# Prompt attention in a hybrid decoder step: two score banks in turn, next scores ahead of this step's transpositions, no constant products

**Trace summary.** How to read it: one execution, slowest core, us unless ns; L and a number is a source line. 1 busy time by engine, 2 the same in 40 slices (tenths; PEclk the granted TensorE clock), 3 DMA queues, 4 the chain that set the end, 5 groups by cost and what they waited for, 6 DMA issues and landing times. The chain is left out here.

```text
span 2243.1 us, 40135 instructions
## 1 busy us (share of the span) xinstructions
PE 2048.9 (91%) x16901; PEld 1849.7 (82%) x16901; DVE 928.2 (41%) x1458; ACT 806.6 (36%) x1491; POOL 678.0 (30%) x364
## 2 busy tenths in 40 slices
PE   4998897898799999999989988969969999999997
PEld 4997664686789999999989865648759899999996
DVE  5422534533344343355435055354332533334555
ACT  4433323435243222233354332344531432223434
POOL 0341101531223334344323211044203234334431
PEclk8998886889799999999999978868969999999999
DMA  4231002334212223232043110042422122222311
GB/s 162 76 66 40 7 5 88 144 115 137 75 53 76 76 81 107 75 105 79 29 127 90 31 31 1 25 156 103 148 80 92 50 76 76 95 92 75 108 66 41
DMA packets 178785, 177.19 MB, mean 79 GB/s; under 512 B 51098, under 2 KB 159298, under 8 KB 174368
## 3 DMA queue, kind: packets, MB, share of 16 engines
q1 hardware_dynamic: 171364, 132.58, 19.3%
q0 software_dynamic: 7168, 41.95, 5.2%
q10 hardware_dynamic: 100, 0.46, 0.1%
HBM read 166.11 MB, written 8.86 MB: 78 GB/s over the span
## 5 line engine op out<-in xcount | busy, mean ns | idle before, releaser
L315 POOL TENSOR_TENSOR w_low<-ring,w_high 128x1024 fp32r<-128x1024 f32 x120 | 290.6, 2422 | 608.0 <-ACT w_high L311 488.2
L311 ACT ACTIVATE w_high<-ring 128x1024 fp32r<-128x1024 f32 x166 | 175.2, 1056 | 480.4 <-PE ps L334 395.8
L334 PE MATMUL ps<-x_high,w_high 128*128 128x272 f32 x1408 | 291.9, 289 | 0.0
L334 PE MATMUL ps<-x_low,w_high 128*128 128x272 f32 x1408 | 289.5, 287 | 0.0
L334 PE MATMUL ps<-x_high,w_low 128*128 128x272 f32 x1408 | 288.5, 287 | 0.0
L2599 PE MATMUL ps<-hidden_part,w_high 128*128 128x272 f32 x1408 | 235.7, 289 | 3.8 <-DVE xT L2871 3.8
L334 PEld LDWEIGHTS ps<-x_low,w_high 128*128 128x128 f32 x1408 | 221.0, 188 | 0.0
L334 PEld LDWEIGHTS ps<-x_high,w_low 128*128 128x128 f32 x1408 | 220.4, 188 | 0.0
L334 PEld LDWEIGHTS ps<-x_high,w_high 128*128 128x128 f32 x1408 | 219.8, 188 | 0.0
L2599 PEld LDWEIGHTS ps<-hidden_part,w_high 128*128 128x128 f32 x1408 | 199.6, 189 | 5.1 <-DVE xT L2871 3.9
L2836 DVE TENSOR_SCALAR arena<-arena,parb 128x560 f32<-128x560 f32 x44 | 84.4, 1918 | 255.8 <-ACT arena L2726 255.8
(11 more groups left out here) (435 smaller groups left out, 3880.9 us busy)
## 6 DMA issues: line engine op xcount, KB each, us to landing
ring<-in_ffn_w_up SPq DMA_DIRECT2D x44, 1024.0 KB, 5.4
ring<-in_ffn_w_down SPq DMA_DIRECT2D x20, 1024.0 KB, 5.1
ring<-in_w_in SPq DMA_DIRECT2D x18, 1024.0 KB, 5.3
ring<-in_w_out SPq DMA_DIRECT2D x8, 1024.0 KB, 5.3
ring<-in_ple_w_gate SPq DMA_DIRECT2D x8, 1024.0 KB, 5.3
big<-in_state_ssm SPq DMA_DIRECT2D x16, 256.0 KB, 4.3
out_ssm_sample<-big SPq DMA_DIRECT2D x4, 1024.0 KB
arena<-in_x_prompt SPq DMA_DIRECT2D x1, 2048.0 KB
```

The lines of the kernel that those rows point to most:

```text
L311: act.activation(wh[:, i % 2], ring[:, n % RING, :, c0:c0 + P], ACT.Copy).then_inc(s_high, 1)
L315: pool.tensor_tensor(low[:, i % 2], ring[:, n % RING, :, c0:c0 + P], wh[:, i % 2].bitcast(F32), ALU.subtract).then_inc(s_low, 1)
L334: last = pe.matmul(ps[:, b + h, 0:HALF], w[:, i % 2, k, :], x[:, k, h * HALF:(h + 1) * HALF], start=(k == 0 and x is x_high and w is wh), ...
```

**Starting point.**

| what | us |
|---|---|
| median of three runs | 2256.13 |
| profiled execution, its time | 2244.91 |
| its span | 2243.1 |
| TensorE busy | 2048.9 (91%) |
| VectorE busy | 928.2 (41%) |
| ScalarE busy | 806.6 (36%) |
| GpSimd busy | 678.0 (30%) |
| attention stage, first scores to last value products, layer 0 | 242.2 to 377.0 |
| the same, layer 1 | 1333.1 to 1469.2 |

**Task.**

```python
def block(inp):
    ql, qr, qp = inp
    s = jnp.einsum("bqhr,bkr->bhqk", ql, kv) + jnp.einsum("bqhd,bkd->bhqk", qr, kr)
    s = s.astype(jnp.float32) * MLA_SCALE
    s = jnp.where(k_pos[None, None, None, :] <= qp[None, None, :, None], s, -jnp.inf)
    p = jax.nn.softmax(s, axis=-1).astype(kv.dtype)
    return jnp.einsum("bhqk,bkr->bqhr", p, kv)
```

**Modification.** There are still two banks, but each belongs to the even or the odd steps, and a step's transpositions go into the bank that held its own scores. In TensorE's order the scores of step i+1 stand ahead of the transpositions of step i; on VectorE the maximum of step i+1 stands ahead of the normalisation of step i; on ScalarE the exponential of step i+1 stands ahead of the copy of step i. Scores of step i wait for the copy of step i-2 instead of the exponential of step i-1. The copy of a tile's latents moves from the exponential to the copy of probabilities. The constant products go.

```diff
+            def step_bank(i):
+                return B_M + i % 2
...
                     def scores(i):
-                        if i:
-                            e.wait_ge(s_p, i)
+                        if i >= 2:
+                            e.wait_ge(s_ptk, i - 1)
...
-                            dst = ps[:, B_M, j * nk:(j + 1) * nk]
+                            dst = ps[:, step_bank(i), j * nk:(j + 1) * nk]
...
-                    def keep_running(bank, n):
-
-                        for _ in range(n):
-                            pe.matmul(ps[:, bank, 0:256], ident, C("sel")[:, 0:256], start=True, stop=True)
-
                     def probs_across(i):
-                        if i:
-                            e.wait_ge(s_ptk, i)
-                        keep_running(B_M + 1, 3)
                         e.wait_ge(s_pn, i + 1)
                         for k in range(step_cols(i) // P):
-                            last = pe.transpose(ps[:, B_M + 1, k * P:(k + 1) * P], Pp[:, i % 2, k * P:(k + 1) * P], ident)
+                            last = pe.transpose(ps[:, step_bank(i), k * P:(k + 1) * P], Pp[:, i % 2, k * P:(k + 1) * P],
+                                                ident)
...
                     outputs(1)
+                    scores(1)
                     probs_across(0)
-                    scores(1)
                     latents(0)
                     tokens_and_scores(3)
+                    scores(2)
                     probs_across(1)
-                    scores(2)
                     latents(1)
...
                         if b % 2 == 0:
+                            scores(7 + b // 2)
                             probs_across(6 + b // 2)
-                            scores(7 + b // 2)
...
                     step_max(0)
                     output(1)
                     next_state(1)
+                    step_max(1)
                     step_normed(0)
                     decayed_scores(2)
-                    step_max(1)
                     weighted_tokens(3)
+                    step_max(2)
                     step_normed(1)
-                    step_max(2)
...
-                    step_normed(5)
-                    for i in range(6, 9):
+                    for i in range(6, 10):
                         step_max(i)
-                        step_normed(i)
-                    step_max(9)
+                        step_normed(i - 1)
                     e.wait_ge(s_dck, 1)
                     updated(0)
+                    step_max(10)
                     step_normed(9)
-                    step_max(10)
...
-                        if i - 1 in LAST_OF:
-                            latents_kept(LAST_OF[i - 1], i - 1)
...
                     def probs_kept(i):
                         qt, hs = steps[i]
+                        if i - 1 in LAST_OF:
+                            latents_kept(LAST_OF[i - 1], i - 1)
                         e.wait_ge(s_pt, i + 1)
...
                     new_keys()
+                    step_exps(1)
                     probs_kept(0)
-                    step_exps(1)
                     ssd_tile(3)
+                    step_exps(2)
                     probs_kept(1)
-                    step_exps(2)
```

More of the change, by code:

```diff
@@ L1102, in _ @@
                     outputs(1)
+                    scores(1)
                     probs_across(0)
-                    scores(1)
                     latents(0)
                     tokens_and_scores(3)
+                    scores(2)
                     probs_across(1)
-                    scores(2)
                     latents(1)
                     outputs(2)
+                    scores(3)
                     probs_across(2)
-                    scores(3)
                     latents(2)
                     tokens_and_scores(4)
+                    scores(4)
                     probs_across(3)
-                    scores(4)
                     latents(3)
                     outputs(3)
+                    scores(5)
                     probs_across(4)
-                    scores(5)
                     latents(4)
@@ L1125, in _ @@
                     states_across(0)
+                    scores(6)
                     probs_across(5)
-                    scores(6)
                     latents(5)
@@ L1309, in step_max @@
                         nk, s0, n = P * (qt + 1), 4 * qt + hs[0], len(hs)
-                        S3 = ps[:, B_M, 0:n * nk].rearrange("p (h k) -> p h k", h=n)
+                        S3 = ps[:, step_bank(i), 0:n * nk].rearrange("p (h k) -> p h k", h=n)
                         e.wait_ge(s_s, i + 1)
@@ L1358, in _ @@
                     next_state(1)
+                    step_max(1)
                     step_normed(0)
                     decayed_scores(2)
-                    step_max(1)
                     weighted_tokens(3)
+                    step_max(2)
                     step_normed(1)
-                    step_max(2)
                     output(2)
                     next_state(2)
+                    step_max(3)
                     step_normed(2)
                     decayed_scores(3)
-                    step_max(3)
                     weighted_tokens(4)
+                    step_max(4)
                     step_normed(3)
-                    step_max(4)
                     output(3)
                     next_state(3)
+                    step_max(5)
                     step_normed(4)
@@ L1377, in _ @@
                     decay_spread()
-                    step_max(5)
                     gated(0)
-                    step_normed(5)
-                    for i in range(6, 9):
+                    for i in range(6, 10):
                         step_max(i)
-                        step_normed(i)
-                    step_max(9)
+                        step_normed(i - 1)
                     e.wait_ge(s_dck, 1)
                     updated(0)
+                    step_max(10)
                     step_normed(9)
-                    step_max(10)
                     updated(1)
@@ L1520, in step_exps @@
                         if n == 1:
-                            act.activation(Pp[:, i % 2, 0:nk], ps[:, B_M, 0:nk], ACT.Exp, bias=stat[:, 1, s0:s0 + 1],
+                            act.activation(Pp[:, i % 2, 0:nk], ps[:, step_bank(i), 0:nk], ACT.Exp, bias=stat[:, 1, s0:s0 + 1],
                                            scale=SCALE_MLA, accum_out=stat[:, 2, s0:s0 + 1]).then_inc(s_p, 1)
                         else:
-                            act.activation(Pp[:, i % 2, 0:n * nk], ps[:, B_M, 0:n * nk], ACT.Exp, scale=SCALE_MLA
+                            act.activation(Pp[:, i % 2, 0:n * nk], ps[:, step_bank(i), 0:n * nk], ACT.Exp, scale=SCALE_MLA
                                            ).then_inc(s_p, 1)
-                        if i - 1 in LAST_OF:
-                            latents_kept(LAST_OF[i - 1], i - 1)
                     def latents_kept(qt, i):
@@ L1540, in probs_kept @@
                             e.wait_ge(s_pv, i - 1)
-                        act.activation(PTs[:, i % 2, 0:step_cols(i)], ps[:, B_M + 1, 0:step_cols(i)], ACT.Copy
+                        act.activation(PTs[:, i % 2, 0:step_cols(i)], ps[:, step_bank(i), 0:step_cols(i)], ACT.Copy
                                        ).then_inc(s_ptk, 1)
@@ L1567, in _ @@
                     new_keys()
+                    step_exps(1)
                     probs_kept(0)
-                    step_exps(1)
                     ssd_tile(3)
+                    step_exps(2)
                     probs_kept(1)
-                    step_exps(2)
+                    step_exps(3)
                     probs_kept(2)
-                    step_exps(3)
                     ssd_tile(4)
+                    step_exps(4)
                     probs_kept(3)
-                    step_exps(4)
+                    step_exps(5)
                     probs_kept(4)
-                    step_exps(5)
                     final_state()
                     state_kept(0)
+                    step_exps(6)
                     probs_kept(5)
-                    step_exps(6)
                     state_kept(1)
+                    step_exps(7)
                     probs_kept(6)
                     squares(0)
-                    step_exps(7)
                     state_kept(2)
                     state_kept(3)
+                    step_exps(8)
                     probs_kept(7)
-                    step_exps(8)
                     state_kept(4)
                     factors(0)
+                    step_exps(9)
                     probs_kept(8)
-                    step_exps(9)
                     state_kept(5)
                     state_kept(6)
+                    step_exps(10)
                     probs_kept(9)
-                    step_exps(10)
                     state_kept(7)
```

**Predicted.** The prediction took TensorE to bound the attention stage: 5 us lost in all as new waits outweigh removed calls, plus 10 us from a lower clock, gave 2271 us, range 2244 to 2300.

**Effect.** New time over old: 1.0188, so slower.

The changed kernel takes 2294.48 us (median of 4 runs, 2292.55 to 2294.93) against 2253.51 us (4 runs, 2248.82 to 2260.27): a ratio of 1.0188, 95% interval 1.0157 to 1.0218 (the ratios given here differ slightly from the quotients of the medians). It is 41 us slower.

The account below looks back on a forecast made before the run.

Parts of the forecast that it names:

- TensorE bounds the stage: Attention stage, about 135 us in each of two layers: TensorE is the engine never far behind, almost without gaps in later steps.
- the change opens a wait in every step but the last: Attention stage: VectorE takes the maximum of step i+1 before normalising step i, leaving TensorE nothing before step i's transpositions.
- a step of one head: Attention stage: TensorE stands still about 2.0 us where the constant products' call cost 1.46 us at most.
- the steps of several heads: Attention stage: passes over 512 columns, 3.7 us, plus 0.6 us for the copy: 4.3 against 3.3 us.
- calls and waits together would lose 2 us a layer: Attention stage: constant-product calls removed against new waits added, summed by step to 2 us a layer lost, 5 us in all.
- the stage's mean clock falls by a tenth or less: Attention stage: some 15 us more gaps a layer lower the clock; 95 us of products 5 us longer a layer, 10 in all.
- the low clock where TensorE has gaps: Attention stage before the change: granted clock read as 0.57 where TensorE had gaps, 0.97 where constant-product calls filled them.
- The way to the other side: Attention stage: clock holds, 20 us of calls go, waits are half the sum, giving 2238 us; chance of faster 0.16.

**Why the direction was right and the size was not.**

The forecast was 2271 us, 15 us slower; measured were 2294.48 us, 41 us slower, near the upper end of the range. The kernel became slower because the constant products were taken out, and with them the clock. TensorE's granted clock in the attention stage fell from 0.77 to 0.65, and the products that both kernels share went from 102.1 to 125.7 us in layer 0, which is all of that stage's growth from 134.8 to 158.0 us: the calls that went were made up for by longer waits. With three constant products a step put back into the new order the kernel took 2244.65 us, a ratio of 0.9992 (0.9962 to 1.0022) to the kernel before; with them taken out of the old order alone it took 2270.90 us at a clock of 0.64. So about 20 of the 41 us come with the removal in either order. The rest comes only where the new order lacks the products, since its waits are then longer than those of the old order.

- That TensorE bounds the stage, and that the change opens a wait in every step but the last, held. The wait was put at 2.0 us for a step of one head and measured 1.78 to 2.33 us, but for 2.95 us in step 4, where VectorE's multiplication took 1.59 us instead of 0.42 beside a GpSimd operation of 4.01 us; the steps of several heads were put at 4.3 us with the copy and measured 4.32, 4.87 and 3.50 us.
- That calls and waits together would lose 2 us a layer was near: they went from 32.7 to 32.3 us in layer 0 and from 33.8 to 32.7 in layer 1, so they lost nothing. Being near was partly luck, since the prediction's own figures do not give 2: three steps of several heads at 1.0 us and seven of one head at 0.5 us, less 1.5 us for the last, are about 5 us a layer.
- The step that failed is the estimate "that the stage's mean clock falls by a tenth or less, which makes some 95 us of products 5 us longer a layer". Its mechanism was right and its size was not: the clock fell by 0.12, and the products got 23.6 us longer in layer 0 and 20.7 in layer 1. The arithmetic was off even by its own numbers: from a mean of 0.77, a fall of a tenth of full speed makes 95 us of products 95 x 0.77 / 0.67 - 95 = 14 us longer, and a fall of a tenth of the mean itself 11 us. I had read the clock of two stretches and not the mean of the stage, and took a small figure without working it out. With 20 us or so a layer for 5, the sum would have come out near 2300 us.
- The prediction also put the low clock where TensorE has gaps. In the kernel before, the wait of 3.13 us ahead of step 4's transpositions was still granted 0.97; the 14.92 us of products behind it, without a gap, were granted 0.55, and the 14.73 us after those 1.00 (stretch, its length, TensorE's busy time, then weight loads, VectorE, ScalarE, GpSimd; granted clock; transfers):

```profile
299.21:302.35 3.14, 0.01 (x2) 0.01 (x1) 3.06 (x4) 0.00 (x0) 2.86 (x1) 0.97 0.00 0
302.35:317.27 14.92, 14.92 (x59) 10.38 (x59) 4.45 (x9) 3.05 (x7) 0.00 (x0) 0.55 0.06 18
317.27:332.00 14.73, 14.71 (x123) 9.97 (x123) 4.53 (x13) 6.40 (x11) 0.00 (x0) 1.00 0.01 2
```

Here the price of the gap was paid by the products behind it, so the length of the gaps alone is a poor measure of it.

- The way to the other side, in which the clock holds and 20 us of calls go, did not come about: neither order holds the clock without the products. More products did raise it. With the waits of the new order filled by constant products throughout, the clock was 0.90 and 0.85 and the kernel took 2230.17 us, 0.9% under the kernel before. The old order with its waits filled was not run, so what the new order adds to that is not shown.
- The new order is neither a loss nor a gain while the products stay: with three a step in both orders the times agree. With none, it takes 24 us more at nearly the same clock (0.65 and 0.64), since TensorE's waits are 32.3 us in layer 0 against 22.3. It puts the next maximum ahead of this step's normalisation on VectorE and leaves TensorE nothing to do meanwhile.

The Trainium skill, "TensorE: Matmul & The Clock Gate", Part 1, says that the array's clock is throttled by default and released by activity, with 1.2 and 2.4 GHz as the two levels. This case's traces agree: whole stretches of 15 us or more were granted 1.00 (1302.12 to 1317.12 us in the kernel before) or 0.50 of the full clock (1317.23 to 1334.23 us in the changed one), and in the new order the stage's clock in layer 0 was 0.65 without constant products, 0.82 with three a step and 0.90 with the waits filled. A transposition takes 272 ns at the least and 476 to 477 ns at the most in the kernel before and in the changed one, and what moved is how many are slow, with the median going from 273 to 421 ns.

**What to carry to other kernels.**

Work that computes nothing may be what keeps TensorE's other work at full speed. Before it is taken out, read the granted clock of the stretch and price the real products at the lower clock, working the ratio out rather than guessing it. And when two steps are overlapped, ask what the engine does in the new gap: here the reordered kernel was faster than the kernel before only with its gaps filled.

**What the runs showed that was not expected.**

That filling more gives more was not in the prediction. The kernel in the new order with 8, 9, 6, 4, 6, 4, 4, 5, 4, 4 and 0 products in the steps has 6 us more of constant products in layer 0 than the kernel before, and a stage 11.6 us shorter. In layer 1 the same kernel's stage was 5.9 us shorter.

The kernel before, with nothing changed, also ties time to clock: of its 19 runs beside the experiments, the three with a mean granted clock of 0.902 or 0.903 over the whole kernel took 2260.24 to 2261.47 us, and the five at 0.913 to 0.915 took 2234.55 to 2241.12 us.

The profiles also differ where nothing was changed. From the end of the first stage to the start of the second it is 956.1 us before and 964.9 after (966.0 in the old order without the products, 957.4 and 959.2 in the new order with three a step and with the waits filled). Part of it goes with a clock that stays low longer in layer 1, shortly ahead of the second stage; of before and then of after:

```profile
1285.12:1302.12 17.00, 13.14 (x51) 10.02 (x52) 7.71 (x21) 9.66 (x16) 0.00 (x0) 0.60 0.45 130
1302.12:1317.12 15.00, 15.00 (x89) 9.27 (x90) 8.05 (x21) 3.90 (x8) 2.50 (x2) 1.00 0.00 1
```
```profile
1317.23:1334.23 17.00, 15.01 (x49) 10.18 (x47) 8.66 (x23) 6.03 (x10) 2.49 (x2) 0.50 0.13 40
1334.23:1349.23 15.00, 15.00 (x83) 10.27 (x82) 5.82 (x15) 1.86 (x5) 0.00 (x0) 0.81 0.01 1
```

The stretches are counted back from the start of the second stage and hold nearly as many TensorE instructions (140 and 132), but not the same transfers (130 and 40 GB/s in the first), so they compare only roughly. The two kernels without constant products are the longer ones here; whether that follows from the change or is chance in single executions was not tried and stays open. The two stages alone make 42.8 us, about the 41 us by which the medians differ; the two profiled executions differ by 50 us, and the one of before (2244.91 us) was faster than its median.
